# Recurrence levels one to five of a hybrid decoder layer: one product for two tiles instead of one product for each tile

## The chip, the cores and the metric

The kernel runs on one core of one Trainium2 chip. The metric is the device time of one execution in microseconds (us). The engines are named as the profile names them: PE is TensorE (its weight loads are listed apart as PEld), DVE is VectorE, ACT is ScalarE, POOL is GpSimd, SP is SyncE, whose queue (SPq) issues nearly all DMAs.

## What is computed

One inference step of a layer for 1024 prompt tokens and 32 sample tokens (8 sequences of 4), width 1024. A projection gives seven parts; four heads of differential attention and four heads of a gated linear recurrence (HGRN2) work on them; an output projection and a gated MLP with a short convolution follow. Only the recurrence is touched by the change. For one head, with queries q, keys k, values v (128 wide) and b the running sum of log f:

```python
def hgrn_chunk(S, q, logf, kk, v):
    b = jnp.cumsum(logf, axis=2)
    diff = b[:, :, :, None, :] - b[:, :, None, :, :]
    dec = jnp.exp(jnp.where(causal[None, None, :, :, None], diff, -jnp.inf))
    A = jnp.einsum('bhtk,bhsk,bhtsk->bhts', q, kk, dec)
    o = jnp.einsum('bhts,bhsv->bhtv', A, v) + jnp.einsum('bhtk,bhkv->bhtv', q * jnp.exp(b), S)
```

A pairs each query t with each key s at or before it, and the decay between the two depends on the channel, so A is not one plain product.

## The kernel before, in words

The kernel has two stages. The **trunk** does projection, attention and recurrence head by head; the **tail** does the output projection and the MLP. Each engine runs its own list of instructions in the order written; semaphores join the lists. That order is written out by hand: in the trunk the lists of PE, ACT and DVE interleave the recurrence of head h with the projections of head h+1 (`recurrence`), and the attention of head h+1 with its own projections (`attention`). The last head has no next projections; `last_recurrence` interleaves it with the attention of the sample tokens, whose cached keys and values come by DMA.

**The recurrence.** Tokens are cut into 8 tiles of 128 (`NT = 8`), and each tile's 128x128 block of A, stored with keys on the partitions, is `AT[:, t, :]`. It is built in levels. Level 0 is the diagonal. Level l (1 to 7) covers pairs in the same block of 2^l tokens whose key lies in the left half of the block and whose query in the right half (halves of w = 2^l / 2 tokens). Taking the last token of the left half as a middle, the decay splits into a key factor and a query factor, so the level is a plain product. For every level four engines work in turn on a buffer X, of which there are four in rotation:

- POOL, `distances` (L567 to L574): left columns get middle minus b (L573), right columns b minus middle (L574), one instruction each for all tiles.
- ACT, `level` (L1191): exp of X.
- DVE, `weigh` (L1495 to L1502): left columns times the keys KK (L1501), right columns times the queries RQ (L1502).
- PE, `level` (L704 to L720): the products, into a PSUM bank of 128x512, the 8 tiles side by side at 64 columns each. For levels 1 to 5 (L713) a tile's stationary operand is the whole tile of X (128 columns) and the moving operand its 64 right columns; so 64 rows of every product (those of right columns) are of no use. For levels 6 and 7 (L718) each block has a product of its own, at its own place in the array.
- DVE, `level` (L1512 to L1519): one predicated copy puts the bank into the right columns of AT under a mask of the level.

The buffers tie levels together: POOL may write level l only when PE has done level l-4 (same X buffer); a bank takes a level only when DVE has emptied it. Two banks `rec` alternate over a fixed list of uses (`L_USE` and the constants beside it), shared with the state updates (L737), sample outputs (L745, L747), sample updates (L756), attention squares (L777) and outputs (L768, L769).

**The order around the levels**, on PE in `recurrence`: level 1, a projection unit (24 matmuls, L143 to L145), level 2, sums (L636), sample levels (L726), state updates (L737), a unit, levels 3 and 4, a unit, sums, level 5, sample outputs, a unit, sums, level 6, a unit, level 7, sample updates, attention squares; then `attention` of the next head: scores (L667), turning of the values (`v0` in bank TA, `v1` in TB, L641), and the outputs of the head just finished. `outputs` waits for the copy of level 7 and uses `AT[:, t, :]` as moving operand. `TA_ORDER` and `TB_ORDER` list the uses of the two transpose banks in each head; each use waits until the one before it was emptied. On DVE the order is: copy of level 7, sample updates (L1557), then the maxima of the next head's scores (L1434).

The mask of the levels comes by DMA at the start (L473), with other tables on the semaphore `late_in`.

Of the kernel before, what the change touches and what calls it, by code (L numbers as in the profile page):

```python
# [17 lines left out]
I32 = mybir.dt.int32  # L18
# [148 lines left out]
TA_ORDER = ["v0", "v2", "k1", "a0", "a1", "a2", "a3", "a4", "a5", "kd0", "a6", "a7", "kd2", "ri0", "ri2"]  # L167
# [67 lines left out]

def level_tokens(l):
    return TT if l < SLEVELS else T


def trunk(nc, io, keep, room, at):  # L240
# [6 lines left out]
    with ExitStack() as ctx:  # L247
# [40 lines left out]
        smask = sb("smask", [P, 2, NS])  # L288
        xT = part(17632, KC * TT).rearrange("p (k t) -> p k t", k=KC)
# [126 lines left out]
        with nc.Block() as block:  # L416
            @block.sync
            def _(sp):
# [146 lines left out]
            def _(pool):  # L565
                tt = nc.gpsimd.tensor_tensor

                def distances(h, l):

                    n, w = level_tokens(l), 2 ** l // 2  # L570
                    bl, xl = blocks_of(B, 2 ** l, n), blocks_of(X[(l - 1) % 4], 2 ** l, n)
                    mid = bl[:, :, 0, w - 1:w].broadcast_to([P, n // (2 * w), w])
                    tt(xl[:, :, 0, :], mid, bl[:, :, 0, :], ALU.subtract)  # L573
                    tt(xl[:, :, 1, :], bl[:, :, 1, :], mid, ALU.subtract).then_inc(d_ready, 1)  # L574
# [37 lines left out]
            def _(pe):  # L612
# [11 lines left out]
                def sums(h, i, n):  # L624

                    j = sums_of(h, i, n)
                    if j == 0:
                        pe.wait_ge(keep["late_in"], 6 * 16)
# [75 lines left out]
                def level(h, l):  # L704
                    u = L_USE[l]
                    pe.wait_ge(x_ready, h * (LEVELS - 1) + l)
                    bank = bank_free(h, u)
                    n, w = P // 2 ** l, 2 ** l // 2
                    for t in range(NT):
                        tile = X[(l - 1) % 4][:, t * P:(t + 1) * P]  # L710
                        pairs = blocks_of(tile, 2 ** l, P)
                        if w < HP // 2:
                            last = mm(bank[:, t * HP:(t + 1) * HP], tile, pairs[:, :, 1, :], start=True, stop=True)  # L713
                        else:

                            for b in range(n):
                                first = b * 2 * w
                                last = mm(bank[first:first + w, t * HP + b * w:t * HP + (b + 1) * w], pairs[:, b, 0, :], pairs[:, b, 1, :],  # L718
                                          start=True, stop=True, tile_position=(0, first))
                    last.then_inc(rec_ready[u % 2], 1)  # L720

# [37 lines left out]
                def outputs(h):  # L759
                    pe.wait_ge(rec_free[L_USE[7] % 2], rec_use(h, L_USE[7]))  # L760
# [137 lines left out]
                def recurrence(h):  # L898
# [33 lines left out]
                    sample_updates(h)  # L932
                    attention_squares(h)

                def last_recurrence(h):
# [34 lines left out]
                    sample_updates(h)  # L970
                    attention_squares(h)
# [428 lines left out]
            def _(dve):  # L1400
# [96 lines left out]
                def weigh(h, l):  # L1497

                    xl = blocks_of(X[(l - 1) % 4], 2 ** l, level_tokens(l))
                    dve.wait_ge(ex_ready, h * (LEVELS - 1) + l)  # L1500
                    v.tensor_tensor(xl[:, :, 0, :], xl[:, :, 0, :], blocks_of(KK, 2 ** l, level_tokens(l))[:, :, 0, :], ALU.mult)  # L1501
                    v.tensor_tensor(xl[:, :, 1, :], xl[:, :, 1, :], blocks_of(RQ, 2 ** l, level_tokens(l))[:, :, 1, :], ALU.mult).then_inc(x_ready, 1)  # L1502
# [9 lines left out]
                def level(h, l):  # L1512
                    u = L_USE[l]
                    n, w = P // 2 ** l, 2 ** l // 2
                    mask = keep["lmask"][:, P + (l - 1) * HP:P + l * HP].rearrange("p (o n w) -> p o n w", o=1, w=w).broadcast_to([P, NT, n, w])
# [3 lines left out]
                    v.copy_predicated(AT.rearrange("p t (n s w) -> p t n s w", s=2, w=w)[:, :, :, 1, :], mask,  # L1519
                                      rec[u % 2].rearrange("p (t n w) -> p t n w", t=NT, w=w)).then_inc(rec_free[u % 2], 1)  # L1520
# [100 lines left out]
                def recurrence(h):  # L1621
# [26 lines left out]
                    sample_updates(h)  # L1648

# [47 lines left out]
                def last_recurrence(h):  # L1697
# [37 lines left out]
                    sample_updates(h)  # L1735
                    sample_attended(1)
# [79 lines left out]
                dve.wait_ge(keep["late_in"], 6 * 16)  # L1816
# [1247 lines left out]
def constants():  # L3064
# [24 lines left out]
    halves = [lm[:, l].reshape(P, P // 2 ** l, 2, 2 ** l // 2)[:, :, 1].reshape(P, P // 2) for l in range(1, LEVELS)]  # L3089
    c["c_lmask"] = np.concatenate([lm[:, 0]] + halves, 1)  # L3090
# [74 lines left out]
```

## Time and profile before

| | |
|---|---|
| median of 3 runs | 1463.38 us (1461.72 to 1465.55) |
| span of the profiled execution, first to last instruction | 1460.0 us |
| busy: PE, PEld, DVE, ACT, POOL | 97%, 91%, 69%, 49%, 44% of the span |
| trunk | from 0 to about 654 us |
| recurrences of heads 0 to 3 (from level 0 to the end) | from about 157, 303, 450 and 594 us |
| mean granted TensorE clock | 0.979 of full speed |

The profile gives one execution, of which only the span is known; it lies 3.4 us under the median of the timed runs. PE runs an f32 product in two passes, so 8 products of a level are 16 records. Records of PE overlap: a matmul's own duration contains its way through the array, and what a row of passes costs is read from start to start.

### The profile page before, as it was taken

The page shows a single profiled execution, that of the slowest core. Times are in us where ns is not written, and L with a number is a line of the kernel's source. Part 1 is how long each engine was busy: PE and PEld are TensorE (multiplying, and loading weights), DVE is VectorE, ACT ScalarE, POOL GpSimd, SP SyncE. Part 2 cuts the span into 40 slices and gives each one's busy share as a digit, 9 for nine tenths or more (in the row PEclk, how much of TensorE's full clock was granted, in tenths as well). Part 3 has the DMA queues.
Part 4 walks back from the last instruction along what each step waited for, and adds up shares of the span by engine and source line. Part 5 has one row for each costly group of instructions (what it writes and reads, how often), then busy time and mean ns, then how long its engine had stood idle before and what let it go on. Part 6 is the DMA issues. An engine that isn't in the chain of part 4 may idle for free.

```text
span 1460.0 us, 27925 instructions
## 1 busy us (share of the span) xinstructions
PE 1408.9 (97%) x10382; PEld 1334.8 (91%) x10382; DVE 1009.4 (69%) x1698; ACT 713.5 (49%) x1412; POOL 639.9 (44%) x408
## 2 busy tenths in 40 slices
PE   7999999999999999899998999999999999999998
PEld 5888998899879888769997999999999998999998
DVE  6448554855475558766399787787887777796952
ACT  6537445744574456355355444444444444454452
POOL 0000310031003100414048999999899985464840
PEclk8999989999999999999999999999999999999999
DMA  8221102111211130736431443432234447966862
GB/s 275 96 73 30 32 29 82 51 30 31 75 58 30 32 103 1 212 118 214 142 95 30 132 131 104 130 131 80 95 117 131 131 138 253 351 204 198 255 202 75
DMA packets 174984, 171.41 MB, mean 117 GB/s; under 512 B 9383, under 2 KB 144940, under 8 KB 174892
## 3 DMA queue, kind: packets, MB, share of 16 engines
q1 hardware_dynamic: 173646, 169.38, 36.8%
q8 instruction: 59, 0.97, 0.3%
q10 hardware_dynamic: 1246, 0.79, 0.2%
q14 instruction: 33, 0.27, 0.1%
HBM read 125.75 MB, written 44.39 MB: 117 GB/s over the span
## 4 chain that ended last, share of the span: by engine, by line
PE 44%; DVE 3%; issue 3%; POOL 2%; DMA 2%; ACT 1%; SPq 0%; DVEq 0%; ACTq 0%; POOLq 0%
PE f_up L2331 8%; PE f_up L2333 8%; PE f_up L2332 7%; PE f_gp L2333 6%; PE f_gp L2331 6%; PE f_gp L2332 6%; POOL f_qlo L2298 1%; PE f_dn L2331 1%; PE f_dn L2332 1%; PE f_dn L2333 1%; DMA f_stage<-a_d 1%; DMA f_ksum<-w_down 1%; DVE f_act L2933 0%; DMA a_d<-f_u 0%; DVE f_t2f L2812 0%
## 5 line engine op out<-in xcount | busy, mean ns | idle before, releaser
L143 PE MATMUL z_ps<-h_hi,w_hi 128*128 128x352 f32 x600 | 204.7, 341 | 0.0
L145 PE MATMUL z_ps<-h_hi,w_lo 128*128 128x352 f32 x600 | 196.6, 328 | 0.0
L144 PE MATMUL z_ps<-h_lo,w_hi 128*128 128x352 f32 x600 | 196.4, 327 | 0.0
L2298 POOL TENSOR_TENSOR f_qlo<-f_raw,f_qhi 128x512 fp32r<-128x512 f32 x88 | 152.9, 1748 | 36.8 <-ACT f_qhi L2592 19.1
L2302 POOL TENSOR_TENSOR f_bring<-f_braw,f_bring 128x512 fp32r<-128x512 f32 x77 | 114.4, 1493 | 95.1 <-ACT f_bring L2623 95.0
L578 POOL TENSOR_TENSOR room<-room 128x1056 f32<-128x1056 f32 x4 | 9.7, 2437 | 327.3 <-ACT room L1235 327.3
L2298 POOL TENSOR_TENSOR f_qlo<-f_sum,f_qhi 128x512 fp32r<-128x512 f32 x66 | 130.4, 1988 | 13.6 <-ACT f_qhi L2592 13.5
L2933 DVE TENSOR_TENSOR f_act<-f_stage,f_act 128x264 fp32r<-128x264 f32 x132 | 94.5, 738 | 40.4 <-ACT f_act L2636 40.4
L143 PEld LDWEIGHTS z_ps<-h_hi,w_hi 128*128 128x128 f32 x600 | 116.2, 194 | 1.8 <-issue 1.3
L144 PEld LDWEIGHTS z_ps<-h_lo,w_hi 128*128 128x128 f32 x600 | 116.5, 194 | 0.3
L145 PEld LDWEIGHTS z_ps<-h_hi,w_lo 128*128 128x128 f32 x600 | 115.8, 193 | 0.0
L573 POOL TENSOR_TENSOR room<-room 128x512 f32<-128x512 f32 (+1 forms) x28 | 30.5, 1088 | 179.3 <-DVE room L1465 104.8
L1079 ACT ACTIVATE room<-z_ps 128x352 f32<-128x352 f32 x81 | 37.3, 460 | 138.5 <-PE z_ps L145 129.5
L2636 ACT ACTIVATE f_act<-f_stage 128x264 fp32r<-128x264 f32 x132 | 54.9, 421 | 97.8 <-PE f_gp L2333 35.4
L2592 ACT ACTIVATE f_qhi<-f_raw 128x512 fp32r<-128x512 f32 x88 | 54.8, 625 | 81.8 <-PE f_up L2333 41.7
L2331 PE MATMUL f_gp<-f_act,f_bring 128*128 128x264 f32 x231 | 66.3, 287 | 2.1 <-DVE f_act L2933 2.1
L2331 PE MATMUL f_up<-f_act,f_bring 128*128 128x264 f32 x231 | 66.3, 287 | 0.0
L2332 PE MATMUL f_up<-f_act,f_bring 128*128 128x264 f32 x231 | 66.1, 286 | 0.0
L2333 PE MATMUL f_up<-f_act,f_bring 128*128 128x264 f32 x231 | 66.0, 286 | 0.0
L2332 PE MATMUL f_gp<-f_act,f_bring 128*128 128x264 f32 x231 | 65.8, 285 | 0.0
L2333 PE MATMUL f_gp<-f_act,f_bring 128*128 128x264 f32 x231 | 65.7, 285 | 0.0
L2592 ACT ACTIVATE f_qhi<-f_sum 128x512 fp32r<-128x512 f32 x66 | 41.2, 627 | 34.2 <-PE f_up L2333 30.4
(462 smaller groups left out, 5034.6 us busy)
## 6 DMA issues: line engine op xcount, KB each, us to landing
f_stage<-a_d SPq DMA_DIRECT2D x132, 132.0 KB, 3.2
w_raw<-w_in SPq DMA_DIRECT2D x28, 512.0 KB, 4.0
a_d<-f_u SPq DMA_DIRECT2D x11, 1056.0 KB, 8.6
f_raw<-w_gate SPq DMA_DIRECT2D x22, 512.0 KB, 6.0
f_raw<-w_up SPq DMA_DIRECT2D x22, 512.0 KB, 5.0
f_braw<-w_down SPq DMA_DIRECT2D x44, 256.0 KB, 3.9
f_ksum<-w_down SPq DMA_DIRECT2D x33, 256.0 KB, 3.3
s_d<-f_ksum SPq DMA_DIRECT2D x11, 768.0 KB
```

The source lines that it names most:

```text
L143: nc.tensor.matmul(out, whi[:, k, :], hi[:, k, :], start=(k == 0), stop=False)
L144: nc.tensor.matmul(out, whi[:, k, :], lo[:, k, :], start=False, stop=False)
L145: last = nc.tensor.matmul(out, wlo[:, k, :], hi[:, k, :], start=False, stop=(k == chunks - 1))
L1079: return a(dst[:, piece(n)], bank_of(k)[:, 0:PW], ACT.Copy)
L2298: tt(qlo[i][:, :, :], source(b, i), qhi[i][:, :, :].bitcast(F32), ALU.subtract).then_inc(aw_ready, 1)
L2302: tt(ring[q % SLOTS][:, 1, :, :], braw[q % 8][:, :, :], ring[q % SLOTS][:, 0, :, :].bitcast(F32), ALU.subtract).then_inc(aw_ready, 1)
L2331: mm(out, wh, xh, start=first, stop=False, skip_group_check=goes_on)
L2332: mm(out, wh, xl, start=False, stop=False, skip_group_check=goes_on)
L2333: return mm(out, wl, xh, start=False, stop=last, skip_group_check=goes_on)
L2592: a(qhi[i][:, :, :], source(b, i), ACT.Copy).then_inc(ah_ready, 1)
L2636: a(acts[s % 8][:, 0, :], src, ACT.Copy).then_inc(th_ready, 1)
L2933: v.tensor_tensor(acts[s % 8][:, 1, :], src, acts[s % 8][:, 0, :].bitcast(F32), ALU.subtract).then_inc(tl_ready, 1)
```

## The change

For levels 1 to 5 (`PAIRED = 5`) tile t of the first four and tile t+4 share one product. POOL writes the right columns crossed: those of tile t go to the right places of tile t+4 in X and the other way round (`crossed`); DVE multiplies them there. PE then uses X tile t (left columns of t, right columns of t+4) as stationary operand and X tile t+4 (left columns of t+4, right columns of t) as moving operand, 128 columns each: 4 products a level in place of 8. Left rows of a product hold the level of tile t as before; right rows hold that of tile t+4, with queries on the partitions. So the last four tiles of AT are built turned, for levels 6 and 7 too, and four transposes on PE (`turn_half`, through bank TA as the new use `at`) and one copy on DVE (`half_turned`) turn them back, after the sample updates of the head; `outputs` waits for that copy. The predicated copy of each level becomes two, one for each half of the tiles; a second mask (`turnmask`, 128x448 words) comes by DMA ahead of the tables on `late_in`. Levels 1 and 2 also cover the sample tokens: their right columns, 16 of them, get instructions of their own on POOL and DVE.

```diff
-TA_ORDER = [..., "ri0", "ri2"]
+TA_ORDER = [..., "ri0", "ri2", "at"]
...
+def crossed(x, w):
+    return bass.AP(x.tensor, x.offset + HT + w, [x.ap[0], [-HT, 2], [2 * w, HT // (2 * w)], [1, w]])
+def rights(x, w):
+    return x[:, 0:T].rearrange("p (e b s w) -> p e b s w", e=2, s=2, w=w)[:, :, :, 1, :]
...
+                sp.dma_start(turnmask[:, :], io["c_turnmask"]).then_inc(keep["late_in"], 16)
...
# POOL, distances
+                    if n > T:
+                        rest = slice(T // (2 * w), n // (2 * w))
+                        tt(xl[:, rest, 1, :], bl[:, rest, 1, :], mid[:, rest, :], ALU.subtract)
+                    tt(crossed(X[(l - 1) % 4], w), rights(B, w), mids, ALU.subtract).then_inc(d_ready, 1)
...
# PE, level
-                    for t in range(NT):
-                        if w < HP // 2:
-                            last = mm(bank[:, t * HP:(t + 1) * HP], tile, pairs[:, :, 1, :], start=True, stop=True)
+                    if l <= PAIRED:
+                        for t in range(NT // 2):
+                            rows, columns = X[(l - 1) % 4][:, t * P:(t + 1) * P], X[(l - 1) % 4][:, HT + t * P:HT + (t + 1) * P]
+                            last = mm(bank[:, t * P:(t + 1) * P], rows, columns, start=True, stop=True)
...
+                def turn_half(h):
+                    pe.wait_ge(rec_free[L_USE[7] % 2], rec_use(h, L_USE[7]))
+                    pe.wait_ge(ta_free, ta_use(h, "at") - 1)
+                    for j in range(NT // 2):
+                        last = nc.tensor.transpose(TA[:, j * P:(j + 1) * P], AT[:, NT // 2 + j, :], ident[:, :])
+                    last.then_inc(ta_ready, 1)
...
                 def outputs(h):
-                    pe.wait_ge(rec_free[L_USE[7] % 2], rec_use(h, L_USE[7]))
+                    pe.wait_ge(ta_free, ta_use(h, "at"))
...
                     sample_updates(h)
+                    turn_half(h)
                     attention_squares(h)
...
# DVE, weigh
+                    across = crossed(X[(l - 1) % 4], w)
+                    v.tensor_tensor(across, across, rights(RQ, w), ALU.mult).then_inc(x_ready, 1)
...
# DVE, level
+                    if l <= PAIRED:
+                        both = rec[u % 2].rearrange("p (t n s w) -> p t n s w", t=half, s=2, w=w)
+                        products = [both[:, :, :, 1, :], both[:, :, :, 0, :]]
...
-                    v.copy_predicated(AT.rearrange("p t (n s w) -> p t n s w", s=2, w=w)[:, :, :, 1, :], mask,
-                                      rec[u % 2].rearrange("p (t n w) -> p t n w", t=NT, w=w)).then_inc(rec_free[u % 2], 1)
+                    v.copy_predicated(tiles_of[:, 0:half, :, 1, :], masks[0], products[0])
+                    v.copy_predicated(tiles_of[:, half:NT, :, 0, :], masks[1], products[1]).then_inc(rec_free[u % 2], 1)
+                def half_turned(h):
+                    dve.wait_ge(ta_ready, ta_use(h, "at"))
+                    v.tensor_copy(AT[:, NT // 2:NT, :].rearrange("p t c -> p (t c)"), TA[:, :]).then_inc(ta_free, 1)
...
                     sample_updates(h)
+                    half_turned(h)
```

## Rows read from the trace of the kernel before

**Rows 1.** Busy time of each engine over the span, share, instructions.
```profile
PE 1408.9 (97%) x10382; PEld 1334.8 (91%) x10382; DVE 1009.4 (69%) x1698; ACT 713.5 (49%) x1412; POOL 639.9 (44%) x408
```

**Rows 2.** Waits of PE, the longest in total: us, times, longest.
```profile
PE S L667 <- ACT room L1109: 7.4, 8, 1.1
```

**Rows 3.** Timeline of PE, head 0, state updates to level 5: start, us, what.
```profile
183.48 2.02 PE L737 MATMUL S<-room 128*128 128x128 f32 x16 [0.53 <-DVE room L1519]
185.26 0.41 PE L143 MATMUL z_ps<-h_hi,w_hi 128*128 128x352 f32 x1
...
189.18 3.68 PE L713 MATMUL S<-room 128*128 128x64 f32 x32
192.67 0.41 PE L143 MATMUL z_ps<-h_hi,w_hi 128*128 128x352 f32 x1
...
197.75 1.89 PE L713 MATMUL S<-room 128*128 128x64 f32 x16
```

**Rows 4.** Timeline of DVE, last head, from the copies of level 0: start, us, what.
```profile
602.49 1.36 DVE L1509 COPY_PREDICATED room<-lmask,S 128x512 f32<-128x512 int32 x2
603.74 0.70 DVE L1501 TENSOR_TENSOR room<-room 128x528 f32<-128x528 f32 x1
...
607.41 0.68 DVE L1422 COPY room<-TB 128x512 f32<-128x512 f32 x1
608.00 0.27 DVE L1417 COPY room<-TA 32x128 f32<-32x128 f32 x1
608.20 1.29 DVE L1519 COPY_PREDICATED room<-lmask,S 128x512 f32<-128x512 int32 x1
```

**Rows 5.** Timeline of DVE, head 0: copies of levels 1 and 2, weighing of level 5.
```profile
176.43 1.33 DVE L1519 COPY_PREDICATED room<-lmask,S 128x512 f32<-128x512 int32 x1 [0.97 <-PE S L713]
...
182.03 1.30 DVE L1519 COPY_PREDICATED room<-lmask,S 128x512 f32<-128x512 int32 x1 [1.15 <-PE S L713]
...
194.11 0.69 DVE L1502 TENSOR_TENSOR room<-room 128x512 f32<-128x512 f32 x1
```

**Rows 6.** Timeline of PE, head 2, end of the recurrence and start of attention.
```profile
509.54 2.07 PE L777 MATMUL S<-room,ones 128*128 128x512 f32 x4 [0.48 <-DVE room L1557]
...
511.96 0.66 PE L641 MATMUL TA<-ident,room 128*128 128x128 f32 x4
512.45 0.60 PE L641 MATMUL TB<-ident,room 128*128 128x128 f32 x4
```

**Rows 7.** Timeline of DVE, head 2, the same stretch.
```profile
508.27 2.16 DVE L1557 SCALAR_TENSOR_TENSOR room<-room,ends,S 128x128 f32<-128x128 f32 x8 [0.43 <-PE S L756]
512.10 0.49 DVE L1434 TENSOR_TENSOR room<-S,bias_room 128x128 f32<-128x128 f32 x2 [1.68 <-PE S L667]
```

**Rows 8.** Timeline of POOL, head 0: clearing of AT, distances of level 5.
```profile
163.13 0.95 POOL L593 MEMSET room<- 128x1024 f32 x1 [3.03 <-PE TB L641]
...
176.48 1.04 POOL L573 TENSOR_TENSOR room<-room 128x512 f32<-128x512 f32 x1 [10.27 <-PE S L713]
```

**Rows 9.** Timeline of SP's queue at the start: the mask of before.
```profile
17.94 0.43 SPq L473 DMA_DIRECT2D lmask<-c_lmask  x1
```

**Rows 10.** By stretch, last head: busy PE, PEld, DVE, ACT, POOL, then PEclk, DMA share, GB/s.
```profile
600.00:625.00 25.00, 22.49 (x238) 18.85 (x237) 23.99 (x50) 6.79 (x11) 8.59 (x7) 1.00 0.84 259
```

**Rows 11.** Timeline of PE, last head: sample scores behind level 4, a wait that DVE ends.
```profile
622.24 1.92 PE L807 MATMUL S<-s_KT,s_QZ 128*32 128x256 f32 x16 [0.26 <-DVE s_KT L1664]
```

**Rows 12.** By stretch as in rows 10, head 0, behind the sample outputs.
```profile
202.00:206.00 4.00, 4.00 (x15) 4.00 (x16) 2.44 (x5) 3.58 (x5) 0.00 (x0) 0.50 0.00 0
```

**Rows 13.** Timeline of PE, heads 0 and 2: sample outputs, and sums behind the next unit.
```profile
199.91 2.44 PE L747 MATMUL S<-room 128*128 128x4 f32 x16
208.78 0.75 PE L636 MATMUL S<-room,blk 128*128 128x352 f32 x2
...
493.26 2.25 PE L747 MATMUL S<-room 128*128 128x4 f32 x16
500.56 0.75 PE L636 MATMUL S<-room,blk 128*128 128x352 f32 x2
```

More of the change, by code:

```diff
@@ L233, in blocks_of @@
     return x[:, 0:n].rearrange("p (b s w) -> p b s w", s=2, w=w // 2)
+HT = T // 2
+PAIRED = 5
+def crossed(x, w):
+    return bass.AP(x.tensor, x.offset + HT + w, [x.ap[0], [-HT, 2], [2 * w, HT // (2 * w)], [1, w]])
+def rights(x, w):
+    return x[:, 0:T].rearrange("p (e b s w) -> p e b s w", e=2, s=2, w=w)[:, :, :, 1, :]
 def level_tokens(l):
@@ L627, in sums @@
                     if j == 0:
-                        pe.wait_ge(keep["late_in"], 6 * 16)
+                        pe.wait_ge(keep["late_in"], 7 * 16)
                         pe.wait_ge(skew_ready, H)
@@ L708, in level @@
                     n, w = P // 2 ** l, 2 ** l // 2
-                    for t in range(NT):
-                        tile = X[(l - 1) % 4][:, t * P:(t + 1) * P]
-                        pairs = blocks_of(tile, 2 ** l, P)
-                        if w < HP // 2:
-                            last = mm(bank[:, t * HP:(t + 1) * HP], tile, pairs[:, :, 1, :], start=True, stop=True)
-                        else:
+                    if l <= PAIRED:
+                        for t in range(NT // 2):
+                            rows, columns = X[(l - 1) % 4][:, t * P:(t + 1) * P], X[(l - 1) % 4][:, HT + t * P:HT + (t + 1) * P]
+                            last = mm(bank[:, t * P:(t + 1) * P], rows, columns, start=True, stop=True)
+                    else:
+                        for t in range(NT):
+                            pairs, turned = blocks_of(X[(l - 1) % 4][:, t * P:(t + 1) * P], 2 ** l, P), t // (NT // 2)
                             for b in range(n):
-                                first = b * 2 * w
-                                last = mm(bank[first:first + w, t * HP + b * w:t * HP + (b + 1) * w], pairs[:, b, 0, :], pairs[:, b, 1, :],
+                                first = b * 2 * w + turned * w
+                                last = mm(bank[first:first + w, t * HP + b * w:t * HP + (b + 1) * w], pairs[:, b, turned, :], pairs[:, b, 1 - turned, :],
                                           start=True, stop=True, tile_position=(0, first))
                     last.then_inc(rec_ready[u % 2], 1)
+                def turn_half(h):
[4 more added lines that the diff above has]
+                    last.then_inc(ta_ready, 1)
                 def sample_levels(h):
@@ L970, in last_recurrence @@
                     sample_updates(h)
+                    turn_half(h)
                     attention_squares(h)
@@ L1514, in level @@
                     n, w = P // 2 ** l, 2 ** l // 2
-                    mask = keep["lmask"][:, P + (l - 1) * HP:P + l * HP].rearrange("p (o n w) -> p o n w", o=1, w=w).broadcast_to([P, NT, n, w])
+                    half = NT // 2
+                    masks = [m.rearrange("p (o n w) -> p o n w", o=1, w=w).broadcast_to([P, half, n, w])
+                             for m in (keep["lmask"][:, P + (l - 1) * HP:P + l * HP], turnmask[:, (l - 1) * HP:l * HP])]
+                    tiles_of = AT.rearrange("p t (n s w) -> p t n s w", s=2, w=w)
+                    if l <= PAIRED:
+                        both = rec[u % 2].rearrange("p (t n s w) -> p t n s w", t=half, s=2, w=w)
+                        products = [both[:, :, :, 1, :], both[:, :, :, 0, :]]
+                    else:
+                        both = rec[u % 2].rearrange("p (t n w) -> p t n w", t=NT, w=w)
+                        products = [both[:, 0:half], both[:, half:NT]]
                     before = L_USE[l - 1] if l > 1 else L_USE[0] + 1
@@ L1735, in last_recurrence @@
                     sample_updates(h)
+                    half_turned(h)
                     sample_attended(1)
@@ L1815, in _ @@
                 last.then_inc(rel_ready, 1)
-                dve.wait_ge(keep["late_in"], 6 * 16)
+                dve.wait_ge(keep["late_in"], 7 * 16)
                 link(v.tensor_tensor(lprod, lq[:, 0:4:2, :], lq[:, 1:4:2, :], ALU.mult))
@@ L3089, in constants @@
     halves = [lm[:, l].reshape(P, P // 2 ** l, 2, 2 ** l // 2)[:, :, 1].reshape(P, P // 2) for l in range(1, LEVELS)]
+    lefts = [lm[:, l].T.reshape(P, P // 2 ** l, 2, 2 ** l // 2)[:, :, 0].reshape(P, P // 2) for l in range(1, LEVELS)]
+    c["c_turnmask"] = np.concatenate(lefts, 1)
     c["c_lmask"] = np.concatenate([lm[:, 0]] + halves, 1)
```

16 lines of the change are left out of this document (13 added, 3 removed).

## Prediction

> **What bounds the kernel now.** I read the page's busy times first: PE is busy 97% of the span [rows 1], no other engine over 70%. Then the waits of PE: the longest in total, scores waiting for softmax exponentials, is 7.4 us over the whole kernel [rows 2]. So nearly everything that PE no longer does is time won, unless another engine is full just there. Third, the timeline of PE through a recurrence. Levels 3 and 4 stand back to back: 32 passes of 64 columns from 189.18 to 192.67 us, 0.109 us a pass. The state updates, 16 passes of 128 columns, take from 183.48 to 185.26, 0.111 us a pass [rows 3]. A pass costs the same with 64 columns or 128: the number of passes sets the price, not the columns. Last, the stretches of the last head: from 600 to 625 us DVE is busy 23.99 of 25 us and PE 22.49 [rows 10]. There DVE is the bound, and the sample scores at 622.24 start when DVE has copied their keys [rows 11]. This head must be counted apart.
>
> **The change, part by part.** *Products of levels 1 to 5.* A level has 8 products, 16 passes, 16 x 0.109 = 1.74 us; it gets 4 products of 128 columns, 8 passes, 8 x 0.111 = 0.89. That is 0.86 a level, 4.28 a head. Levels 6 and 7 keep their count. The Trainium skill (TensorE: Matmul & The Clock Gate, Back-to-back issue gap) gives about 81 ns for a pass of 128 columns with its weight load; by that the new level would take 0.65 us and the time would come out some 4 us lower. The state updates show 0.111, and the measurement decides.
>
> *Copies on DVE.* One copy of 512 columns becomes two of 256. Back to back, a plain PSUM copy of 512 goes on after 0.59 us (607.41 to 608.00) and one of 128 after 0.20; on that line 256 takes 0.33, a pair 0.67, so a level costs y = 0.07 more. The predicated copies of level 0 keep a similar pace, 1.25 us for two [rows 4]. New is that for levels 1 to 5 the copy reads PSUM in runs of w words with gaps of w. No row shows that; the nearest is the weighing of level 1, which walks SBUF in every second word and takes 0.70 for 528 columns [rows 4], the length of an unbroken one at level 5 [rows 5]. I take y = 0.07; the bounds are 0 and 0.6 (each half takes as long as a whole).
>
> Where it bites: copies of levels 1 and 2 lie on a chain of DVE that ends in the state updates; PE already idles 0.53 us for that [rows 3]. Before the copy of level 2 DVE idles 1.15 [rows 5]; level 2 now arrives 0.86 sooner after level 1, so 0.3 is left, which I leave out as a margin. PE then waits 2y longer. Copies of levels 3 and 4 and the weighing stand ahead of level 5: weighed at 194.80 before, needed at 197.75 [rows 3, 5]. PE comes four levels sooner (3.4 us), while DVE moves by two levels (1.7), and its idle before levels 3 and 4 closes the rest only in part: I work with 1.1 us left. A head thus loses 2y, and 2y - 1.1 more where that is positive: 0.14.
>
> *Extra columns of levels 1 and 2* (16 columns, one more instruction on POOL and one on DVE each): at most the 0.20 of the 128-column copy, taken as 0.1. In heads 0 to 2 DVE is idle behind both. POOL has 3.03 us idle before it clears AT, which hides them and a slower crossed write [rows 8]. What POOL does beside DVE matters more: copies with POOL running take 1.33 against about 0.7 alone [rows 4, 5, 8]; but POOL's work for levels 5 to 7 keeps its size.
>
> *The turn.* Four transposes take 0.49 us (v0 to v1, 511.96 to 512.45). They stand where PE idles 0.48 before the attention squares [rows 6], so I take nothing; without that cover 0.5 a head, 2.0 in all. Their wait, for the copy of level 7, is one that the second half of the sample updates has already. DVE's copy of 512 (0.68) follows the sample updates, which end at 510.43 [rows 7], so it ends near 511.2. Queued behind it on DVE are the next maxima, after 1.68 us of idle: hidden. On PE v0 now waits for it, and behind v0 stand v1, the outputs and the next unit; v0 starts at 511.96, so 0.8 us are left.
>
> *The mask.* One more DMA on SP's queue; the mask of before took 0.43 to issue [rows 9], and the new one is smaller (448 words a row against 576). What follows on SP is pushed by that: 0 to 0.5, and I take 0, as the first sums, which wait for the tables, come tens of microseconds later.
>
> *Last head.* DVE is full until the sample scores, so the gain of levels 1 to 4 turns into waiting, and DVE adds three copies and two small multiplications ahead of them: 3y + 0.2 = 0.41. Level 5 comes after: 0.86. Net 0.45.
>
> **Sum:** 3 x (4.28 - 0.14) + 0.45 = 12.9 us. The profiled span of 1460.0 becomes 1447.1. It lies 3.4 us under the median of 1463.4; the median becomes **1450.5**. Timed runs of before lie within 2 us of their median, so this case alone is 1448.5 to 1452.5.
>
> **Rivals.** *The clock stays up.* The sample outputs feed PE 4 columns a pass; behind them, in head 0, the granted clock is 0.50, the lower level of 1.2 GHz [rows 12]. The unit behind them takes from 202.35 to 208.78 in head 0 (6.43 us) and from 495.51 to 500.56 in head 2 (5.05) [rows 13], against 3.92 for the unit behind the state updates (185.26 to 189.18) [rows 3]: 2.5 and 1.1 lost, head 1 taken between. Level 5, just ahead, becomes half as long and streams twice the columns a pass. If the clock then does not fall, 4.7 to 6.1 more are won: 1444.4 to 1445.8. Against it: the sample outputs themselves do not change. 0.2.
>
> *Broken PSUM reads cost.* y between 0.3 and 0.6: 3 x (4.28 - 0.6) + 0.86 - 0.2 - 0.9 = 10.8, or 3 x (4.28 - 1.2 - 0.1) + 0.66 - 1.8 = 7.8; 1452.6 to 1455.6. 0.1.
>
> *DVE becomes the bound of every recurrence, slower.* The place is the copies of levels 1 to 4. Written out, the gain is 16.8 - 15y: nothing is left at y = 1.12, and slower by over 0.3% needs y = 1.41. At y = 1.5 (elements of a broken read taking nearly four times as long) it is 5.7 slower: 1469.1. Against it stands the unbroken pace of every second word in SBUF [rows 4]. 0.04. The Trainium skill (SBUF — State Buffer, Door 1: The DMA port swizzle) speaks for this rival: it says PSUM has lines of 8 bytes, and that a pattern which is not contiguous slows matmuls significantly; the copy of level 1 uses one word of each line. It gives no price for DVE, and no row here has one.
>
> *The products do not get cheaper.* Should a pass with 128 columns of X cost twice one of 64, PE does the same work plus turns: 0 to 3 us more, 1463 to 1466, no change. The 0.111 us of the state updates is against it. 0.06.
>
> **How the numbers follow.** My forecast has 0.6, the rivals 0.2, 0.1, 0.04 and 0.06. A measurement of this kernel can tell 0.3%, 4.4 us, from no change: below 1459.0 is faster, above 1467.8 slower. Faster 0.9, same 0.06, slower 0.04. The range takes the first two rivals in, with 1 us beyond each: 1443.5 to 1456.5.
>
> **What would show it.** Right: level lines of PE with 40 records a head at some 0.11 us in place of 80; the recurrences of heads 0 to 2 shorter by about 4 us each, the last by less than 1, PE idle there between 600 and 625; predicated copies near 0.45 us each without POOL; no wait of PE at v0 for DVE; PE's wait before the state updates near 0.6. Wrong: half copies near 0.7 or longer, or a wait of PE at level 4 or 5 for the weighing (DVE is the bound); passes near 0.2 us; PE waiting at v0; a unit behind the sample outputs at another length than 5 to 6.5 us (the clock).

## The result, and the profile after

The changed kernel takes 1440.64 us (median of 4 runs, 1438.69 to 1443.03), the kernel before beside it 1462.55 (1455.04 to 1465.55): ratio 0.986, 95% interval 0.982 to 0.989. That is 21.9 us less where 12.9 were forecast, and 2.9 us below the low end of the range. One thing must be known of the kernel before to read this: of its 56 runs made beside the experiments, 45 have a mean granted clock of 0.977 to 0.983 and take 1459.8 to 1466.2 us, and 11 have 0.986 to 0.991 and take 1451.4 to 1457.8. The profiled execution of before is of the first kind (0.979), that of after has 0.986. The two rows are of the view of spans and granted clocks, before and after.

```profile
core 0: 1460.0 us, clock 0.979
```

```profile
core 0: 1439.5 us, clock 0.986
```

PE's busy time on the page falls by 25.2 us against [rows 1], DVE's rises by 5.7:

```profile
PE 1383.7 (96%) x10238; PEld 1309.6 (91%) x10238; DVE 1015.1 (71%) x1738; ACT 713.3 (50%) x1412; POOL 636.1 (44%) x416
```

The timeline of PE in head 0 after the change (start, us, what; the unit's own rows are left out):

```profile
173.11 1.06 PE L735 MATMUL S<-room 128*128 128x128 f32 x8
...
180.37 2.02 PE L769 MATMUL S<-room 128*128 128x128 f32 x16 [0.59 <-DVE room L1571]
...
186.05 1.95 PE L735 MATMUL S<-room 128*128 128x128 f32 x16
...
192.86 1.05 PE L735 MATMUL S<-room 128*128 128x128 f32 x8
...
194.18 1.95 PE L779 MATMUL S<-room 128*128 128x4 f32 x16
...
201.46 0.75 PE L659 MATMUL S<-room,blk 128*128 128x352 f32 x2
202.14 0.60 PE L742 MATMUL S<-room 128*32 128x32 f32 x32
...
206.70 0.97 PE L742 MATMUL S<-room 128*64 128x64 f32 x16
207.59 2.09 PE L788 MATMUL S<-room 32*128 32x128 f32 x16
209.61 0.66 PE L751 MATMUL TA<-ident,room 128*128 128x128 f32 x4
210.12 2.06 PE L809 MATMUL S<-room,ones 128*128 128x512 f32 x4
```

Levels 3 and 4 (186.05) are 16 passes in place of the 32 of [rows 3], and level 5 is 8. PE's wait ahead of the state updates is 0.59, as it was 0.53 before. The sums behind the next unit start 201.46 − 194.18 = 7.3 us after the sample outputs began; in [rows 13] it is 208.78 − 199.91 = 8.9. The transposes stand at 209.61, and the squares follow without a wait. The squares are the same four passes of 512 columns in both kernels. Here is their row in head 0 of the kernel before:

```profile
217.72 3.22 PE L777 MATMUL S<-room,ones 128*128 128x512 f32 x4 [0.48 <-DVE room L1557]
```

3.22 us before, 2.06 after. The table by stretch gives the clock at both places (stretch, its length, busy PE, PEld, DVE, ACT, POOL, then PEclk, DMA share, GB/s), before:

```profile
203.00:207.00 4.00, 4.00 (x15) 4.00 (x14) 3.44 (x5) 3.76 (x5) 0.00 (x0) 0.50 0.00 0
...
217.70:220.90 3.20, 3.19 (x6) 0.94 (x6) 0.90 (x4) 1.58 (x2) 0.00 (x0) 0.59 0.01 3
```

and after:

```profile
198.00:202.00 4.00, 4.00 (x19) 3.65 (x18) 2.97 (x5) 2.88 (x5) 0.00 (x0) 0.77 0.00 0
...
210.10:212.20 2.10, 2.10 (x8) 0.67 (x6) 1.51 (x5) 0.90 (x1) 0.00 (x0) 1.00 0.00 0
```

So in head 0 the clock goes to its lower level, 1.2 GHz, behind the sample outputs in both kernels, but for less long after: it is 0.50 from 201.3 to 207.8 us before and from 196.5 to 199.8 after. Head 1 is like head 0; in head 2 of after the clock does not fall there at all (472.0 to 478.9: 1.00). At the squares it is down before, in heads 0 and 1, and full after. Where the 20.5 us between the two profiled executions lie, taken from the starts of PE's rows (us; heads 0, 1, 2):

| stretch | before | after | saved |
|---|---|---|---|
| level 0 to the sample outputs (levels 1 to 5) | 43.25, 43.22, 43.21 | 38.83, 38.87, 38.83 | 13.15 |
| sample outputs to level 6 | 9.56, 9.55, 7.99 | 7.96, 7.98, 6.85 | 4.31 |
| level 6 to the sample updates | 5.72, 5.76, 5.76 | 5.45, 5.44, 5.47 | 0.88 |
| sample updates to the squares | 2.53, 2.53, 2.53 | 2.53, 2.54, 2.53 | 0 |
| squares to the outputs | 4.82, 4.83, 3.35 | 3.35, 3.35, 3.35 | 2.95 |
| outputs to the next level 0 | 80.83, 80.79, 81.38 | 80.80, 80.80, 81.31 | 0.09 |
| last head, from level 0 to PE's first row of the phase behind | 59.65 | 61.32 | −1.67 |
| ahead of head 0, and behind the last head | 156.7 + 806.1 | 155.4 + 806.6 | 0.8 |

On DVE a copy has become two (timeline, head 0: copies of level 1, the copy of the turned tiles, the next maxima):

```profile
174.21 0.75 DVE L1570 COPY_PREDICATED room<-lmask,S 128x256 f32<-128x256 int32 x1
174.76 0.78 DVE L1571 COPY_PREDICATED room<-turnmask,S 128x256 f32<-128x256 int32 x1
...
210.93 0.68 DVE L1576 COPY room<-TA 128x512 f32<-128x512 f32 x1
...
212.68 0.49 DVE L1468 TENSOR_TENSOR room<-S,bias_room 128x128 f32<-128x128 f32 x2 [1.08 <-PE S L690]
```

The copy of the turned tiles (210.93) fits into DVE's idle time; 1.08 us of it is left where [rows 7] had 1.68.

### The profile page after: what moved, and what is told of

Read it like the earlier page. It is cut to its first block, busy times and chain, and to the rows that moved or that the text cites. A ratio compares the mean times of both kernels' runs of the same rounds, so it can differ in the third digit from the quotient of the medians.

```text
span 1439.5 us, 27690 instructions
## 1 busy us (share of the span) xinstructions
PE 1383.7 (96%) x10238; PEld 1309.6 (91%) x10238; DVE 1015.1 (71%) x1738; ACT 713.3 (50%) x1412; POOL 636.1 (44%) x416
## 4 chain that ended last, share of the span: by engine, by line
PE 47%; DVE 5%; DMA 2%; issue 1%; SPq 0%; ACT 0%; ACTq 0%; DVEq 0%
PE f_up L2389 8%; PE f_up L2391 8%; PE f_up L2390 8%; PE f_gp L2391 6%; PE f_gp L2389 6%; PE f_gp L2390 6%; DMA f_stage<-a_d 1%; PE f_dn L2389 1%; PE f_dn L2390 1%; PE f_dn L2391 1%; DMA f_ksum<-w_down 0%; DVE f_act L2991 0%; DMA a_d<-f_u 0%; DVE f_t2f L2870 0%; DVE f_t L2887 0%
## 5 line engine op out<-in xcount | busy, mean ns | idle before, releaser
L2356 POOL TENSOR_TENSOR f_qlo<-f_raw,f_qhi 128x512 fp32r<-128x512 f32 x88 | 158.1, 1806 | 40.4 <-ACT f_qhi L2650 23.0
L2360 POOL TENSOR_TENSOR f_bring<-f_braw,f_bring 128x512 fp32r<-128x512 f32 x77 | 111.5, 1455 | 97.9 <-ACT f_bring L2681 97.7
L2356 POOL TENSOR_TENSOR f_qlo<-f_sum,f_qhi 128x512 fp32r<-128x512 f32 x66 | 120.9, 1845 | 13.0 <-ACT f_qhi L2650 13.0
```

The lines of the kernel that those rows point to most:

```text
L2356: tt(qlo[i][:, :, :], source(b, i), qhi[i][:, :, :].bitcast(F32), ALU.subtract).then_inc(aw_ready, 1)
L2360: tt(ring[q % SLOTS][:, 1, :, :], braw[q % 8][:, :, :], ring[q % SLOTS][:, 0, :, :].bitcast(F32), ALU.subtract).then_inc(aw_ready, 1)
```

## The experiments

Three questions: are the 13.15 us the passes; what keeps the clock up at two places; and why is the last head longer. The stretches that decide, for all kernels (heads 0, 1, 2; us):

| kernel | level 5 streams | transposes ahead of the squares | sample outputs to level 6 | squares to outputs |
|---|---|---|---|---|
| before | 64 columns | none | 9.6, 9.6, 8.0 | 4.8, 4.8, 3.4 |
| e9_elsewhere | 64 | none (4 elsewhere) | 8.0, 6.9, 9.6 | 4.8, 3.4, 4.8 |
| e8_filler | 64 | 4 dead ones | 9.6, 8.0, 8.0 | 3.4, 3.4, 3.4 |
| e1_wide | 128 | none | 8.0, 8.0, 6.9 | 3.4, 3.4, 3.4 |
| e7_wide5 | 128 | none | 8.0, 6.9, 8.0 | 4.9, 3.4, 3.4 |
| e3_noturn | 128 | none | 6.9, 8.0, 8.0 | 3.4, 4.8, 4.9 |
| e10_noturn_filler | 128 | 4 dead ones | 8.0, 6.9, 8.0 | 3.4, 3.4, 3.4 |
| after, e2, e4, e5, e11, e12 | 128 | the turn | 6.9 or 8.0 | 3.4 |

Both stretches go in steps: the first is 6.9 us without a fall of the clock, 8.0 with a short one and 9.6 with a long one; the second is 3.4 without a fall and 4.8 to 4.9 with one. Each kernel is one profiled execution here, and where a fall comes differs between heads that run the same instructions, so heads are counted.

### The passes: each product twice

```diff
+                            mm(bank[:, t * P:(t + 1) * P], rows, columns, start=True, stop=True)
                             last = mm(bank[:, t * P:(t + 1) * P], rows, columns, start=True, stop=True)
```

> The kernel after, but every paired product is issued twice into the same place, so that the number of passes is that of before and everything else is that of after. Passes theory: 40 passes of 0.109 us come back in heads 0 to 2, +4.3 us each, and up to 0.9 us in the last head, where VectorE is the bound: 1440.6 + 13 to 14 = 1454 to 1455; what is then left of the gain, 8 us, is not the passes'. If the shorter recurrence alone made the clock better, it falls as before and the time goes back to about 1461.

Measured: 1453.40 us, ratio 0.993 (0.991 to 0.995). Heads 0 to 2 take 26.9 + 16.5 us from level 0 to the sample outputs, as before (26.8 + 16.4). Against after that is 12.8 us by the medians, 4.5 a head by the stretches: the passes are worth what the sum said. With 16 passes a level the kernel is still 0.7% faster than before, and the stretch from its squares takes 3.4 in heads 0 to 2.

### One level twice

e4 doubles the product of level 5 alone (the added line stands under `if l == 5`).

> The kernel after with the paired products of level 5 alone issued twice; level 5 stands just ahead of the sample outputs, behind which the clock falls. Passes theory: +0.87 us in each of four heads: 1444.1. Clock theory in the form 'it is the length of the thin stretch, level 5 and sample outputs together, that makes the clock fall for longer': another 1.5 to 2.5 us a head, 1448 to 1450. Clock theory in the form 'columns count': level 5 is now as long as before with twice its columns, so the clock stays as in the kernel after: 1444.1.

Measured: 1445.32 us, ratio 0.988 (0.986 to 0.990). The stretch with level 5 grows from 13.8 to 14.7 us, 0.9 as priced, and behind the sample outputs it stays at 8.0. Doubling level 5 does not bring the fall of before back.

### Wider columns without fewer passes

```diff
-                            last = mm(bank[:, t * HP:(t + 1) * HP], tile, pairs[:, :, 1, :], start=True, stop=True)
+                            last = mm(bank[:, t % 4 * P:(t % 4 + 1) * P], tile, tile, start=True, stop=True)
```

> The kernel before, but every product of levels 1 to 5 streams all 128 columns of its tile instead of 64; still 8 products a level. The products of tiles t and t+4 land on the same 128 columns of the bank, so the recurrence's result is not the reference's. Passes theory (a pass costs 0.11 us whatever its columns, and the clock does not care): no change, 1462.5 within 4 us. Clock theory (twice the columns a pass in the levels keeps the clock up behind the sample outputs and at the attention squares): faster by 3 to 8 us, 1454 to 1459, and the half-clock stretches behind the sample outputs shorter than the 6.8 us of heads 0 and 1 before.

> The kernel before with 128 streamed columns in level 5 alone (products of tiles t and t+4 on the same place, so the recurrence's result is not the reference's). If the columns that count are those just ahead of the sample outputs, this has the whole gain of the run with all five levels wide: 1456 to 1458 against 1462.9. If the clock answers to the columns of the recurrence as a whole, it has a fifth: 1461 to 1462.

The edit shown is e1's, for levels 1 to 5; e7 makes it for level 5 alone. Measured: e1 1456.53 us, ratio 0.996 (0.995 to 0.998); e7 1455.69, ratio 0.995 (0.994 to 0.997). Both stream more and issue as many passes, and both are faster than before. Up to the sample outputs they take what before takes (26.8 + 16.5 in both). The stretch behind the sample outputs is 6.9 to 8.0 in all six heads. Over all kernels it is 9.6 in 4 of the 9 heads in which level 5 streams 64 columns, and in none of the 30 in which it streams 128. What PE streams in level 5, just ahead of the thin passes (those of the sample outputs, 4 columns each), is enough to take the long fall away; the short one stays, in 20 of the 30. The three heads add up to 25.7 us on the average of the 64-column kernels and to 22.8 with 128, so the 4.3 us of the profiled pair are above the mean gain of 2.9.

### The turn taken away, and dead transposes put in

e3 leaves the transposes and the copy back out; e10 puts dead transposes in their place; e8 gives the kernel before the same dead transposes; e9 puts them behind the state updates instead. The edit shown is e10's; in e8 the two lines stand ahead of the wait.

```diff
                 def attention_squares(h):
                     pe.wait_ge(sqa_ready, h + 1)
+                    for j in range(4):
+                        nc.tensor.transpose(TA[:, j * P:(j + 1) * P], ident[:, :], ident[:, :])
```

> The kernel after without the four transposes and the copy that turns the last four tiles back (the outputs of these tiles are then wrong). Theory of the prediction: the transposes lie in the wait ahead of the attention squares, so nothing changes: 1440.6 within 2 us. Rival A: they cost their 0.5 us a head after all: 1438.6. Rival B: they fill the wait and so keep the clock up at the squares: without them the clock falls there in one to three heads, at 1.1 us each: 1442 to 1444.

> The kernel before plus four transposes of the identity into the idle bank TA, whose result nobody reads, ahead of the attention squares of each head, where PE waits 0.48 us for VectorE. Passes theory: hidden in the wait, no change, 1462.9, or up to 2 us slower. Clock theory: they keep the clock up at the squares, where it fell in heads 0 and 1 (4.8 and 4.9 us from the squares to the outputs against 3.4 in head 2): added work makes the kernel faster by 2 to 3.5 us, 1459.5 to 1461.

> The kernel before with the same four transposes of the identity as in the filler run, but directly behind the state updates of each head, far from the squares; their results are read by nobody. They cost TensorE at most 4 x 0.165 = 0.66 us a head, so 2 us over three heads if nothing hides them. Theory L (the clock at a place depends on the work just ahead of that place): the stretch ahead of the squares is as thin as in the kernel before, so the squares take 4.8 us in two of three heads as there and the time is that of the kernel before plus 0 to 2 us, 1463 to 1466. Theory S (the thin stretches are the same everywhere, and any change of the distance from head to head moves which of them end in a fall): the time drops as in the filler run, to about 1456, though nothing was filled in.

> The kernel after without the four turning transposes and the copy back (half of the tiles stay turned, so the outputs of prompts are not the reference's), and in their place four transposes of the identity that nobody reads, with no wait of their own ahead of them and no copy behind them. Theory L (the transposes keep the clock up by being there ahead of the squares): the squares of heads 1 and 2 take 3.3 us and not the 4.8 and 5.0 of the run without transposes, and the time is 1440 to 1443. Theory S (any change of the distance from head to head decides): no forecast from it but that the squares' durations are not bound to the transposes; 1446 would be as in the run without them. If the copy back costs time that the transposes hide, this kernel is under 1440.

Measured: e3 1446.24 us, ratio 0.988 (0.987 to 0.990), so less work made it slower by 5.6 against after, more than its rival B gave; e10 1439.24, ratio 0.987 (0.983 to 0.990); e8 1455.76, ratio 0.995 (0.993 to 0.997), a larger gain than the 2 to 3.5 us forecast (of the 5.6 us between its profiled execution and that of before, the squares are 3.0 and a shorter fall behind the sample outputs of head 1 is 1.6); e9 1458.96 (1452.34 to 1463.57), ratio 0.998 (0.996 to 1.000). The rows of the squares, without the turn (e3, heads 0, 1 and 2):

```profile
209.60 2.07 PE L809 MATMUL S<-room,ones 128*128 128x512 f32 x4 [0.44 <-DVE room L1611]
...
348.57 3.19 PE L809 MATMUL S<-room,ones 128*128 128x512 f32 x4 [0.44 <-DVE room L1611]
...
489.14 3.63 PE L809 MATMUL S<-room,ones 128*128 128x512 f32 x4 [0.44 <-DVE room L1611]
```

with dead transposes in place of the turn (e10, head 1):

```profile
348.44 2.09 PE L811 MATMUL S<-room,ones 128*128 128x512 f32 x4
```

the kernel before with dead transposes there (e8, head 0):

```profile
217.31 0.66 PE L774 MATMUL TA<-ident 128*128 128x128 f32 x4
217.87 2.07 PE L779 MATMUL S<-room,ones 128*128 128x512 f32 x4
```

and with them elsewhere (e9, head 0):

```profile
215.98 3.25 PE L779 MATMUL S<-room,ones 128*128 128x512 f32 x4 [0.48 <-DVE room L1559]
```

The same four passes take 2.07 to 2.09 us or 3.2 and more, and the granted clock goes with it: 0.60 and 0.54 in heads 1 and 2 of e3, 0.59 in e9, 1.00 in e8 and e10. In heads 0 to 2 four transposes between the thin sample updates (32 partitions) and the squares go with a full clock at the squares, whatever they turn; they also cover the 0.44 to 0.48 us in which PE waited for DVE, and no run tells the work from the covered wait. Of the 15 heads without them (before, e1, e3, e7, e9) 7 have the slow squares; of the 27 with them (after, e2, e4, e5, e6, e8, e10, e11, e12) none has. Theory L is borne out for the squares by these rows, e9's forecast (two slow heads of three) among them. The last heads set a limit to it: without the transposes 2 of 5 have slow squares (e1, 3.65; e3, 3.58), with them 1 of 9, that of e11:

```profile
623.26 1.11 PE L753 MATMUL TA<-ident,room 128*128 128x128 f32 x4
624.17 3.59 PE L811 MATMUL S<-room,ones 128*128 128x512 f32 x4
```

There the clock had fallen before the sample updates, to 0.50 from about 618 us on, and the transposes themselves ran at it: 1.11 us in place of 0.66. They did not bring a fallen clock back. By the whole time e9 decides nothing: its median lies between the two forecasts, and its runs, like those of before, scatter over 11 us. e3 and e10 differ by 7 us in their medians, on different chips, but not beyond the intervals of their ratios; there too the rows are the evidence. e10 does without the copy back and is as fast as after, so that copy costs nothing that can be seen.

### Thin passes mixed into wide ones

e6 issues each thin product of the sample outputs between two passes of the next unit (heads 0 to 2), so that no stretch of thin passes is left.

> The kernel after; in heads 0 to 2 the nine thin products of the sample outputs are put between the first matmuls of the projection unit that follows them, so that no stretch of PE streams 4 columns a pass alone. Clock theory: the granted clock no longer falls behind the sample outputs, and each of the three heads that it still hit (7.9, 8.0 and 6.8 us from the sample outputs to level 6) comes to about 6.6: 1 to 3 us less, 1437.5 to 1439.5. Passes theory: the passes are the same, 1440.6 within 2 us. Rival: level 6 then waits for its weighing, since the sample outputs end later: 0.5 to 1 us a head back.

Measured: 1443.36 us, ratio 0.987 (0.984 to 0.990), no faster than after, though the granted clock is 1.00 in the mixed stretch of heads 1 and 2. Here is head 1:

```profile
333.40:341.00 7.60, 6.15 (x42) 5.77 (x41) 3.53 (x7) 3.91 (x6) 0.00 (x0) 1.00 0.00 0
```

In head 0 the clock fell all the same:

```profile
197.50:200.50 3.00, 3.00 (x11) 3.00 (x12) 1.67 (x3) 2.83 (x4) 0.00 (x0) 0.50 0.00 0
```

So mixing did not keep the clock up everywhere, against the clock theory's forecast. The timelines of head 1, PE and then ACT:

```profile
341.16 0.83 PE L659 MATMUL S<-room,blk 128*128 128x352 f32 x2 [1.61 <-ACT room L1149]
```

```profile
337.06 0.20 ACT L1313 ACTIVATE room<-S 128x32 f32<-128x32 f32 x1 [4.33 <-PE S L797]
337.15 2.00 ACT L1244 ACTIVATE room<-room 128x1024 f32<-128x1024 f32 x2
339.17 1.28 ACT L1149 ACT_TABLE_LOAD   x1
340.46 1.00 ACT L1149 ACTIVATE room<-S,eps 128x352 f32<-128x352 f32 x2
```

The mixed products end later; ACT's evacuation of them comes later, and behind it on ACT stand 2 us of other work, a table load and the logarithm that PE's sums need. What the clock gave back in heads 1 and 2 became a wait of 1.61 us in each.

### The last head

```diff
 # POOL, ahead of distances(h, l)
+                        if h == H - 1 and l == 6:
+                            pool.wait_ge(rec_free[L_USE[2] % 2], rec_use(h, L_USE[2]))
+                        if h == H - 1 and l == 7:
+                            pool.wait_ge(x_ready, h * (LEVELS - 1) + 4)
```

> The kernel after; in the last head POOL starts the distances of level 6 only when VectorE has copied level 2, and those of level 7 only when it has weighed level 4. Collision theory: in the last head the earlier level 2 sets POOL off sooner, onto the weighing of level 3, which then takes 2.73 us in place of 1.20; without that collision the stretch from level 0 to the state updates goes back from 20.1 to about 18.6 us and the time falls by 1.5 to 2.5 us, to 1438 to 1439. Rival, the copies themselves made VectorE's chain longer: the weighing stays and nothing changes, 1440.6.

> The kernel after, with POOL told in the last head to start the distances of level 6 only behind DVE's copies of level 2 (the other of the two delays of the earlier run is left out). Theory P (POOL beside DVE's weighing is what made the last head longer): level 0 to the state updates takes 18.5 us there as with both delays, and not 20.1; the weighing ahead of level 5 stays doubled (0.77 + 1.54 where both delays show 0.68 + 0.68), so the stretch from there to the sample outputs is about 15.4 and not 14.6. The time is 0.8 to 1 us above that with both delays, 1438, and 2 to 3 under that of the kernel after on the same chip. Rival (the delays helped by moving the stretches in which the clock falls, not by DVE's work): the weighing's rows shorten but the stretch from level 0 to the state updates stays near 20.

> The kernel after itself, unchanged, on the chip of the run beside it, so that the two are compared on one chip: 1440.6 as before, within 2 us; the last head 20.1 us from level 0 to the state updates. Of the clock: transposes stand ahead of the squares in all of heads 0 to 2, so the four squares take 2.07 us in each, and no stretch from the sample outputs to level 6 is over 8.1.

e11 has the first of the two waits alone; e12 is the kernel after, on e11's chip. Measured: e5 1437.18 us (1436.05 to 1438.13), ratio 0.982 (0.980 to 0.985); e11 1439.68, ratio 0.986 (0.982 to 0.990); e12 1439.44 (1438.08 to 1443.88), ratio 0.987 (0.983 to 0.991). From level 0 to the state updates the last head takes 18.3 us before, 20.1 after, 20.0 in e12, 18.5 in e5 and 18.4 in e11. The other kernels with paired products and no wait for POOL (e2, e3, e4, e6, e10) take 19.1 to 21.0, those with the products of before (e1, e7, e8, e9) 18.3 to 18.5. DVE's weighing ahead of level 3 and the copies of level 2, after:

```profile
587.55 1.32 DVE L1535 TENSOR_TENSOR room<-room 128x512 f32<-128x512 f32 x1
588.80 1.55 DVE L1544 TENSOR_TENSOR room<-room 128x512 f32<-128x512 f32 x1
590.28 0.71 DVE L1570 COPY_PREDICATED room<-lmask,S 128x256 f32<-128x256 int32 x1
590.79 0.76 DVE L1571 COPY_PREDICATED room<-turnmask,S 128x256 f32<-128x256 int32 x1
591.36 0.66 DVE L1582 COPY_PREDICATED ATS<-slmask,S 32x32 f32<-32x32 int32 x3
...
593.08 3.01 DVE L1600 SCALAR_TENSOR_TENSOR room<-room,ends,S 128x128 f32<-128x128 f32 x8
...
599.93 0.44 DVE L1570 COPY_PREDICATED room<-lmask,S 128x256 f32<-128x256 int32 x1
600.27 0.42 DVE L1571 COPY_PREDICATED room<-turnmask,S 128x256 f32<-128x256 int32 x1
```

POOL at that time, after:

```profile
587.29 1.04 POOL L589 TENSOR_TENSOR room<-room 128x512 f32<-128x512 f32 x1 [0.61 <-PE S L735]
588.29 1.52 POOL L591 TENSOR_TENSOR room<-room 128x512 f32<-128x512 f32 x1
```

PE, after:

```profile
591.70 2.02 PE L769 MATMUL S<-room 128*128 128x128 f32 x16 [1.84 <-DVE room L1571]
```

The same weighing in the kernel before:

```profile
609.94 0.66 DVE L1501 TENSOR_TENSOR room<-room 128x512 f32<-128x512 f32 x1
610.53 0.67 DVE L1502 TENSOR_TENSOR room<-room 128x512 f32<-128x512 f32 x1
611.14 1.31 DVE L1519 COPY_PREDICATED room<-lmask,S 128x512 f32<-128x512 int32 x1
612.24 0.67 DVE L1526 COPY_PREDICATED ATS<-slmask,S 32x32 f32<-32x32 int32 x3
```

POOL at that time, before:

```profile
610.52 1.59 POOL L573 TENSOR_TENSOR room<-room 128x512 f32<-128x512 f32 x1 [0.55 <-PE S L713]
```

and in e11, DVE, the weighing ahead of level 3 and then that of the second wait's place:

```profile
589.06 0.66 DVE L1537 TENSOR_TENSOR room<-room 128x512 f32<-128x512 f32 x1
589.66 0.67 DVE L1546 TENSOR_TENSOR room<-room 128x512 f32<-128x512 f32 x1
...
597.38 0.77 DVE L1537 TENSOR_TENSOR room<-room 128x512 f32<-128x512 f32 x1
598.08 1.54 DVE L1546 TENSOR_TENSOR room<-room 128x512 f32<-128x512 f32 x1
```

Level 2's products now come sooner, POOL takes that as its sign to write the distances of level 6, and its two instructions fall onto DVE's weighing: 590.28 − 587.55 = 2.73 us in place of 611.14 − 609.94 = 1.20. PE waits 1.84 for it. Before, POOL's first instruction started only with the second half of the weighing, and there it was POOL that took longer (1.59 us; 1.04 after) and the weighing that did not. With POOL held back the weighing is short again and the stretch is 18.4; with one wait alone the second place stays long, as theory P said (15.5 us from the state updates to the sample outputs; 14.6 in e5). That second collision is no work of the change: before, the weighing there took 0.68 and 1.53. The Trainium skill (SBUF — State Buffer, Who interferes with whom) says that a VectorE instruction with two inputs in SBUF contends with a GpSimd one that reads SBUF, and one with at most one such input does not: the weighing reads both from SBUF; the update at 593.08, one input of which lies in PSUM, takes 3.01 in before, after and e5 alike, and in e5 POOL runs beside its first 1.0 us. By the whole time e5's median is the lowest of all kernels here; four of its five runs lie under all nine runs of after (1438.08 to 1443.88). They were taken on different chips, so e5 is the best version of the study by its rows, and by its time most likely. e11 against e12 shows nothing in the whole time: in e11's profiled execution the last head lost 3.6 us to the fall of the clock shown above (4.6 us from the sample updates to the squares in place of 2.5, then 6.9 to the outputs in place of 5.4).

## Why the prediction was wrong, and where it was right

The step that failed is the clock. The sum held it at nothing: behind the sample outputs because these do not change, and at the squares without a word, as the turn was counted for its wait alone. The profiled pair shows 7.3 us there, 4.3 and 3.0. A second step, the last head, had the wrong sign.

- **What bounds the kernel:** right for heads 0 to 2. PE's wait ahead of the state updates went from 0.53 to 0.59 us, and what it no longer does is won.
- **Products:** right. 8 passes go at 0.112 us (1.06 for eight records, the last of 0.275); 13.15 us are saved where 3 x 4.14 = 12.4 were forecast. e2 prices the passes at 12.8. The rival *products do not get cheaper* is out. The 81 ns of the Trainium skill (TensorE: Matmul & The Clock Gate, Back-to-back issue gap), which the prediction set beside its 0.111, are not what these f32 passes do.
- **Copies on DVE:** the total was right, one reading behind it wrong. y is 0 for levels 1 and 2 (level 2: 0.51 + 0.57 = 1.08 for a pair, 590.28 to 591.36; 612.24 − 611.14 = 1.10 for one before; level 1 in head 0: 1.13 in both, 174.21 to 175.34 and 176.43 to 177.56) and about 0.05 for levels 3 to 5 (0.33 to 0.34 a half, 599.93 and 600.27; a whole one of before goes on after 0.61, 620.90 to 621.51). I had put the 1.3 us of [rows 5] down to POOL running beside. It isn't that: with POOL idle, in the last head of after, the copies of level 2 take as long. So *broken PSUM reads cost* and *DVE becomes the bound* are out. The rule on 8-byte lines of PSUM (the Trainium skill, SBUF — State Buffer, Door 1: The DMA port swizzle) shows nowhere here: at levels 1 and 2 the broken read takes what the unbroken one took before, and levels 3 to 5 read PSUM with gaps at 0.33 for 256 columns, what the line through plain copies gives. The weighing of level 5, which the prediction called unbroken, itself walks runs of 16 words.
- **The turn:** "I take nothing" was right for the wait, which it replaces: the squares start 2.5 us behind the sample updates in both. What the step left out is the clock: with four transposes in place of that wait the squares run at full clock. 3.0 us in the profiled pair come from that; the rows of e3, e8 and e10 show it.
- **The clock behind the sample outputs:** the rival *clock stays up* had the right place and nearly the right size: 4.7 to 6.1 us forecast, 4.3 in the profiled pair, though the clock still falls in two of three heads, for less long. Of its two conditions the wider columns of level 5 count (e1, e7); that level 5 is half as long does not (e4). Its chance of 0.2 was the failure, with "the sample outputs themselves do not change" as the reason against. This and the squares are 7.3 us, nearly the whole of the 7.6 by which the profiled pair passes the sum. The three timed runs that the prediction had all lie in the group of the lower clock, so the spread of the kernel before could not be seen in them. The trace of before showed the second place also: the squares' row is 2.07 in head 2 [rows 6] and 3.22 in head 0, and I had looked at head 2 alone. Against the 11 runs of before at the higher clock (mean 1454.4) the change is worth 13.8 us, close to the 12.9 of the sum; that is in part luck, since small gains of 2.5 us that the sum left out and the 2.1 us by which the last head misses it cancel.
- **Last head:** wrong in sign. I forecast 0.45 won, level 5's 0.86 less 0.41 on DVE; it lost 1.7. The step "POOL's work for levels 5 to 7 keeps its size" is true, but its time moved: an earlier product releases POOL earlier, onto DVE's weighing.
- **Extra columns, the mask:** right. The new DMA pushes SP's queue by 0.47 us, and nothing in front of head 0 is later.

The parts add up: 12.87 forecast, + 0.73 for passes and copies, + 7.26 clock, + 0.88 ahead of the sample updates, + 0.08, − 2.12 for the last head (1.67 lost in place of 0.45 won), + 0.8 at both ends of the kernel make 20.5. What decides in a given head whether the clock falls stays open: 8 of the 15 heads without transposes kept fast squares, and e1 kept those of heads 0 to 2. The Trainium skill (TensorE: Matmul & The Clock Gate, Part 1: The HAM clock gate, What's actually happening) says the monitor behind the clock isn't tied to a kernel's start, so that the same kernel can change clock at another place from run to run; the 56 runs of before, which scatter over 15 us with their granted clock, agree.

## What to carry to other kernels

Where PE is the bound, count passes, and then look at the granted clock of every thin stretch in all repetitions, not in one: work that streams wide columns ahead of a thin stretch, even work that is thrown away, can return more than it costs. When a product comes earlier, ask which other engine takes its arrival as its start, and which instructions it will then run beside. Compare runs with their granted clocks beside them; here the kernel before differs from itself by nearly 9 us between its two groups.

## What the runs showed of the hardware that was not expected

- A predicated copy of 256 columns goes on after 0.51 to 0.57 us when its runs are one or two words long (levels 1 and 2), and after 0.33 with longer ones; of these, the copies of level 2 and of level 3 in the last head of after had nothing on POOL beside them.
- Sixteen dead transposes, four a head at some 0.56 us (217.31 to 217.87 in e8), made the kernel before faster by 0.5% (e8, interval 0.3% to 0.7%).
- Levels 6 and 7, which keep their count of passes, take 0.60 and 0.97 us in after and 0.70 and 1.15 in before, in each of heads 0 to 2 and in e2 as well. For four of the tiles it has changed which half is stationary, and with it the place of each product in the array; no run here separates the two or was made for the cause.
